# Order of the expert-weight requests and a rebuilt opening in a one-core decoder layer

### Which function is being tuned?

```python
def rms_norm(x, g):
    return x * rsqrt(mean(x * x) + 1e-6) * g

z = rms_norm(x, norm_mix) @ w_in                 # (256, 1024) @ (1024, 5120)
u_pool, u_lru, u_gelu, g_a, g_b = split(z, 5)
y_a = pool_mixer(u_pool) @ w_pool_proj
y_b = (rg_lru(conv(u_lru)) * gelu(u_gelu)) @ w_lru_proj
x = x + (sigmoid(g_a) * y_a + sigmoid(g_b) * y_b) @ w_mix_out
x = x + cross_attention(rms_norm(x, norm_xattn), rms_norm(mem, norm_mem))
xn = rms_norm(x, norm_moe)
gates, chosen = softmax_of_top4(xn @ w_router + b_router)     # 32 experts
for e in range(32):
    g, u = split(xn @ w_gate_up[e] + b_gate_up[e], 2)         # (1024, 2048)
    g, u = min(g, 7), clip(u, -7, 7)
    y = ((u + 1) * g * sigmoid(1.702 * g)) @ w_down[e] + b_down[e]
    x = x + gate[e] * y                                       # tokens that chose e
out = rms_norm(x, norm_final)
```

### What does the change do?

SyncE's loop over the experts is cut in two. Up to its step 14 it requests as before. Then gate-up 16 and 17 are requested with no down between them, and from there on down e is requested behind gate-up e + 1, without a wait of its own, to down 30; down 31 waits until down 29 is used. TensorE's step for expert 31 is written out: gate-up 31, the transposes, down 30, both halves of the output, down 31. ScalarE takes the sigmoid of the last expert ahead of the last row copy but one.

In the opening, only the identity part of the constants is loaded ahead, the rest behind the fourth weight chunk, and the gate-up biases after the first `lrux` unit. VectorE normalises x before it waits for the columns. The first weight chunk is split in two column halves, the activation's parts being made between them, and TensorE takes each half as it is there. TensorE runs 20 matmuls of 128x512 bf16 on zeros first.

```diff
@@ -293,6 +296,8 @@
                     sp.wait_ge(S[USED[n][0]], USED[n][1])
 
             for n in range(NDENSE):
+                if n == RAW:
+                    sp.dma_start(cst[:, P:], consts[:, P:]).then_inc(S["in_rest"], 16)
                 if n >= RAW:
                     slot_free(n - RAW)
                 sp.dma_start(raw[:, n % RAW, :], dense[n]).then_inc(loaded[n % RAW], 16)
@@ -334,15 +339,31 @@
                     for jj in range(DN_CHUNKS // 2):
                         used(r, 0, DN_CHUNKS + DN_CHUNKS * half + 2 * jj + 1)
                         load_down(r, 0, half, jj)
-                with sp.Fori(0, EXPERTS // 2 - 1) as i:
+
+                def next_gate_up(e):
+                    for kk in range(GU_CHUNKS // 2):
+                        used(r, e, 2 * kk + 1)
+                        load_gate_up(LATE[kk], e + 1, kk)
+
+                with sp.Fori(0, SHIFT) as i:
                     for half in range(2):
                         e = i * 2 + (1 + half)
-                        for kk in range(GU_CHUNKS // 2):
-                            used(r, e, 2 * kk + 1)
-                            load_gate_up(LATE[kk], e + 1, kk)
+                        next_gate_up(e)
                         for jj in range(DN_CHUNKS // 2):
                             used(r, e, GU_CHUNKS + 2 * jj + 1)
                             load_down(r, i + 1, half, jj)
+                next_gate_up(2 * SHIFT + 1)
+                next_gate_up(2 * SHIFT + 2)
+                for jj in range(DN_CHUNKS // 2):
+                    load_down(r, SHIFT + 1, 0, jj)
+                with sp.Fori(SHIFT + 1, EXPERTS // 2 - 1) as i:
+                    for half in range(2):
+                        next_gate_up(i * 2 + (1 + half))
+                        for jj in range(DN_CHUNKS // 2):
+                            load_down(r, i + half, 1 - half, jj)
+                for jj in range(DN_CHUNKS // 2):
+                    used(r, EXPERTS - 2, GU_CHUNKS + 2 * jj + 1)
+                    load_down(r, EXPERTS // 2 - 1, 1, jj)
                 with sp.If(r + 1 < n):
                     for kk in range(GU_CHUNKS // 2):
                         if 2 * kk < DN_CHUNKS:
@@ -361,6 +382,7 @@
 
         @block.gpsimd
         def _(pool):
+            pool.wait_ge(S["unit_done"], UNIT["lrux"] + 1)
             pool.dma_start(bgu_sb[:], bgu).then_inc(S["in_bgu"], 16)
             pool.wait_ge(S["yb_done"], 1)
             pool.dma_start(router_w, w_router.rearrange("(k p) e -> p k e", p=P)).then_inc(S["in_router"], 16)
@@ -377,7 +399,7 @@
 
         @block.scalar
         def _(act):
-            act.dma_start(cst[:], consts).then_inc(S["in_cst"], 16)
+            act.dma_start(cst[:, 0:P], consts[:, 0:P]).then_inc(S["in_cst"], 16)
             act.dma_start(col[:], cols).then_inc(S["in_cst"], 16)
 
             def square(i, src, junk, there):
@@ -439,9 +461,12 @@
                 fn(j, ps[:, u % 8, :])
 
             squares(0, res, xs_rows, lambda t: (in_x[t], 16))
-            weights_after("lrux", -3)
+            act.wait_ge(loaded[0], 16)
+            nc.scalar.activation(columns(whi[0])[0], columns(raw[:, 0, :])[0], ACT.Copy).then_inc(S["first_hi"], 1)
             act.wait_ge(S["in_cst"], 32)
             high_from_psum("xT", "h", "norm_mix")
+            nc.scalar.activation(columns(whi[0])[1], columns(raw[:, 0, :])[1], ACT.Copy).then_inc(S["dense_hi_ready"], 1)
+            next_split[0] = 1
             weights_after("lrux", -1)
             act.wait_ge(S["lam_abs"], 1)
             nc.scalar.activation(lam_y, lam_mag, ACT.Exp, scale=-1.0).then_inc(S["lam_exp"], 1)
@@ -602,8 +627,8 @@
                     rows_copied(r, e)
                     gate_sigmoid(r * EXPERTS + e)
                     rows_out(r, e, GU_CHUNKS)
+                gate_sigmoid((r + 1) * EXPERTS)
                 rows_copied(r, EXPERTS)
-                gate_sigmoid((r + 1) * EXPERTS)
                 rows_copied(r, EXPERTS + 1, DN_CHUNKS)
             act.preload_act_table(ACT.Sqrt)
 
@@ -695,18 +720,25 @@
             dve.sem_inc(S["out_done"], 1)
             dve.sem_inc(S["added"], 2)
             dve.sem_inc(S["x_ready"], 1)
+            V.memset(warm, 0.0).then_inc(S["warm_ready"], 1)
+            normalise(0, res, xs_rows)
             dve.wait_ge(S["in_cst"], 32)
             lam0 = col[:, COL["lru_lambda"]:COL["lru_lambda"] + KT]
             link(V.scalar_tensor_tensor(lam_mag, lam0, -1.0, lam0, ALU.mult, ALU.max))
             dve.sem_inc(S["lam_abs"], 1)
+            for h, (high, low, there) in enumerate((("first_hi", "first_lo", 1), ("dense_hi_ready", "dense_lo_ready", 1))):
+                if h:
+                    low_from_psum("xT", "h", "norm_mix")
+                dve.wait_ge(S[high], there)
+                V.tensor_tensor(columns(wlo[0])[h], columns(raw[:, 0, :])[h], columns(whi[0])[h].bitcast(F32),
+                                ALU.subtract).then_inc(S[low], 1)
+            next_low[0] = 1
+            low_weights("lrux", 2)
             V.memset(u_pool[:, :, 0:PAD], 0.0).then_inc(S["pads_zero"], 1)
+            dve.wait_ge(S["in_rest"], 16)
             V.tensor_copy(mat16[:, :, :], cst[:, CONST["before"][0]:CONST["ones"][1]].rearrange(
                 "p (a b) -> p a b", a=2)).then_inc(S["dve_seq"], 1)
             seq[0] += 1
-            normalise(0, res, xs_rows)
-            low_weights("lrux", 0)
-            low_from_psum("xT", "h", "norm_mix")
-            low_weights("lrux", 2)
 
             dve.wait_ge(S["lam_exp"], 1)
             link(V.tensor_scalar(lam_s, lam_y, 2.0, None, ALU.add))
@@ -1096,9 +1128,16 @@
 
                 hi, lo = act_hi[operand], act_lo[operand]
                 for j in range(n_chunks):
-                    w_hi, w_lo = (w.rearrange("p (k n) -> p k n", n=2 * P) for w in parts(name, j))
+                    first = SPLIT_CHUNKS.index(DENSE[name] + j) == 0
+                    if first:
+                        pe.wait_ge(S["first_hi"], 1)
+                        pe.wait_ge(S["first_lo"], 1)
+                    w_hi, w_lo = (w.rearrange("p (k n) -> p k n", n=2 * P)
+                                  for w in ((whi[0][:, :], wlo[0][:, :]) if first else parts(name, j)))
                     b = begin(UNIT[name] + j)
                     for n in range(2):
+                        if first and n:
+                            parts(name, j)
                         cut = slice(n * P, (n + 1) * P)
                         for k in range(KT):
                             if j == 0 and n == 0:
@@ -1143,6 +1182,9 @@
                                                     act_f[:, 2 * h + k, :], start=k == 0, stop=k == 1)
                     last.then_inc(S["unit_done"], 1)
 
+            pe.wait_ge(S["warm_ready"], 1)
+            for _ in range(20):
+                nc.tensor.matmul(ps[:, 7, :], warm[:, 0:P], warm, start=True, stop=True)
             pe.wait_ge(S["in_cst"], 32)
             normed = lambda n: lambda t: (S["normed"], TT * n + t + 1)
             transposed("xT", xs_rows, normed(0))
@@ -1195,6 +1237,7 @@
             token_major("o", "attn")
             transposed("xnT", res, lambda t: (S["freed_dve"], evacuated(UNIT["o"] + 2 * t + 1)[1]))
 
+            pe.wait_ge(S["in_rest"], 16)
             pe.wait_ge(S["router_scaled"], 1)
             b = begin(UNIT["logitT"])
             for kk in range(2):
@@ -1305,9 +1348,8 @@
                 select(r, 1)
                 turn(r, 0)
 
-                def expert(r, i, half):
-
-                    e = i * 2 + (1 + half)
+                def gates(r, e):
+
                     input_ready(r, e)
                     for k in range(GU_CHUNKS):
                         if k == 2:
@@ -1318,6 +1360,11 @@
                             pe.wait_ge(S["up_biased"], r * EXPERTS + e)
                             output(r, e, 1)
                         gate_up(gate_slot(r, e, k), k)
+
+                def expert(r, i, half):
+
+                    e = i * 2 + (1 + half)
+                    gates(r, e)
                     select(r, e + 1)
                     pe.wait_ge(S["h_ready"], r * EXPERTS + e)
                     for j in range(DN_CHUNKS):
@@ -1330,11 +1377,17 @@
                     expert(r, i, 0)
                     expert(r, i, 1)
                 last_pair = EXPERTS // 2 - 1
-                expert(r, last_pair, 0)
+                gates(r, EXPERTS - 1)
+                pe.sem_inc(S["sel_done"], 1)
+                pe.wait_ge(S["added"], 2 * (r * BLOCKS + EXPERTS - 1) + 2)
+                turn(r, EXPERTS - 1)
+                pe.wait_ge(S["h_ready"], r * EXPERTS + EXPERTS - 1)
+                for j in range(DN_CHUNKS):
+                    down(r, last_pair, 0, j)
                 turn_weights(r, EXPERTS)
-                output(r, EXPERTS, 0)
                 pe.wait_ge(S["up_biased"], (r + 1) * EXPERTS)
-                output(r, EXPERTS, 1)
+                for t in range(TT):
+                    output(r, EXPERTS, t)
```

(5 more changed lines are left out.)

### What did one profiled run look like?

One profiled execution on the slowest core, in us unless ns is written; L12 is line 12 of the kernel. 1 busy time (PEld: TensorE's weight loads), 2 busy tenths in 40 slices (PEclk: granted clock), 3 DMA queues, 4 the chain that ended last, 5 costly groups with the idle time before them and its releaser, 6 DMA issues.

```text
span 1280.4 us, 18522 instructions
## 1 busy us (share of the span) xinstructions
PE 1182.2 (92%) x7523; PEld 611.8 (48%) x7523; DVE 481.1 (38%) x742; ACT 250.1 (20%) x352; POOL 5.5 (0%) x11
## 2 busy tenths in 40 slices
PE   6999999999799999999989899999999898999996
PEld 6999998998533333333333333333333333333332
DVE  6767867654423322222322222222223222222224
ACT  5438544534410000100010000001000100000001
POOL 0000100000000000000000000000000000000000
PEclk9999999999899999999999999999999999999999
DMA  8525645535999999999999999999999999999991
GB/s 315 198 103 198 244 160 205 190 133 186 406 427 429 427 428 430 427 428 430 426 428 431 427 428 430 428 426 430 429 426 429 429 426 430 429 426 430 429 426 81
DMA packets 36543, 461.27 MB, mean 360 GB/s; under 512 B 4240, under 2 KB 4256, under 8 KB 5408
## 3 DMA queue, kind: packets, MB, share of 16 engines
q1 hardware_dynamic: 36000, 459.82, 86.0%
q0 software_dynamic: 224, 0.54, 0.1%
q10 hardware_dynamic: 288, 0.46, 0.1%
HBM read 459.76 MB, written 1.05 MB: 360 GB/s over the span
## 4 chain that ended last, share of the span: by engine, by line
DMA 52%; PE 45%; ACT 1%; DVE 1%; issue 1%; SPq 0%; ACTq 0%; DVEq 0%
DMA late<-in_w_gate_up 52%; PE ps L1232 17%; PE ps L1107 5%; PE ps L1108 5%; PE ps L1109 5%; PE ps L1128 2%; PE ps L1127 2%; PE ps L1126 2%; PE ps L1142 2%; PE ps L1283 1%; PE ps L1257 1%; PE ps L1080 1%; DMA col<-in_cols 1%; PE ps L1192 1%; PE ps L1172 1%
## 5 line engine op out<-in xcount | busy, mean ns | idle before, releaser
L1232 PE MATMUL ps<-late,s 128*64 128x512 f32 x1128 | 514.1, 598 | 67.3 <-DMA late<-in_w_gate_up 66.2
L1233 PE MATMUL ps<-late,s 128*64 128x512 f32 x1128 | 514.1, 599 | 0.0
L1232 PEld LDWEIGHTS ps<-late,s 128*64 128x64 f32 x1128 | 143.2, 136 | 392.7 <-issue 252.8
L1001 DVE TENSOR_TENSOR res<-res,ps 128x1024 f32<-128x1024 f32 x66 | 80.6, 1221 | 251.2 <-PE ps L1283 251.2
L1107 PE MATMUL ps<-act_hi,whi 128*128 128x256 f32 x576 | 164.1, 285 | 2.9 <-issue 1.6
L1108 PE MATMUL ps<-act_lo,whi 128*128 128x256 f32 x576 | 163.3, 284 | 0.0
L1109 PE MATMUL ps<-act_hi,wlo 128*128 128x256 f32 x576 | 163.3, 283 | 0.0
L584 ACT ACTIVATE s<-ps 128x512 f32<-128x512 f32 x64 | 34.7, 595 | 569.6 <-PE ps L1233 569.6
L1233 PEld LDWEIGHTS ps<-late,s 128*64 128x64 f32 x1128 | 143.3, 136 | 0.0
L687 DVE TENSOR_TENSOR wlo<-raw,whi 128x2048 fp32r<-128x2048 f32 x48 | 109.6, 2289 | 53.2 <-ACT whi L420 53.1
L1233 PE MATMUL ps<-raw,s 128*64 128x512 f32 x272 | 123.9, 599 | 0.0
(11 more groups left out here) (172 smaller groups left out, 972.4 us busy)
## 6 DMA issues: line engine op xcount, KB each, us to landing
late<-in_w_gate_up SPq DMA_DIRECT2D x125, 2048.0 KB, 25.5
raw<-in_w_down SPq DMA_DIRECT2D x32, 2048.0 KB, 25.6
raw<-in_dense SPq DMA_DIRECT2D x51, 1024.0 KB, 4.8
late<-in_w_down SPq DMA_DIRECT2D x16, 2048.0 KB, 25.3
s<-in_w_down SPq DMA_DIRECT2D x16, 2048.0 KB, 25.3
raw<-in_w_gate_up SPq DMA_DIRECT2D x2, 2048.0 KB, 10.8
s<-in_w_gate_up SPq DMA_DIRECT2D x1, 2048.0 KB, 13.4
res<-in_x SPq DMA_DIRECT2D x2, 512.0 KB, 5.5
```

The costliest lines, as they stand in the source:

```text
L1001: V.tensor_tensor(res[:, t, :], res[:, t, :], ps[:, OUT_BANK[t]:OUT_BANK[t] + 2, :].rearrange("p b n -> p (b n)"), ALU.add)\
L1232: nc.tensor.matmul(ps[0:SLOTS, bank, :], x_tile, lower, start=start, stop=stop)
L1233: return nc.tensor.matmul(ps[SLOTS:P, bank, :], x_tile, upper, start=start, stop=stop)
```

### How fast was the old version?

| | before |
|---|---|
| median of 3 runs | 1285.36 us (1285.27 to 1286.96) |
| the profiled execution, its time | 1282.19 us |
| the profiled execution, its span | 1280.4 us |
| TensorE busy | 1182.2 us (92%) |
| VectorE busy | 481.1 us (38%) |
| ScalarE busy | 250.1 us (20%) |
| HBM read | 459.76 MB, 360 GB/s over the span |

### What did the forecast say?

The opening was taken as a chain through all engines, the expert stage as bound by transfers at 429 GB/s. End 11.8 plus start 2.5 gave 14.3 us less: 1271.0 us, range 1268.0 to 1275.5.

### What happened to the run time?

Run time went down by 1.0%.

| | before | after |
|---|---|---|
| median | 1285.32 us (1282.32 to 1286.96, 4 runs) | 1271.36 us (1270.9 to 1272.12, 4 runs) |
| ratio to before | | 0.9895, 95% interval 0.9883 to 0.9908 |
| the profiled execution, its time | 1282.19 us | 1271.19 us |
| the profiled execution, its span | 1280.4 us | 1269.2 us |
| TensorE busy | 1182.2 us (92%) | 1187.5 us (94%) |

The kernel is faster: 14.0 us between the medians. The two traced executions differ by less, 11.2 us of span, because the traced execution of before (1282.19 us) lies at the lower end of its range.

What follows compares the result with a forecast made beforehand.

Steps and rivals of the forecast that it cites:

- The end gains 11.8 us: End of the expert stage: gate-up 31 lands 9.8 us earlier, near 1234, and the end comes near 1268.6, 11.8 us less.
- The last pair starts at 1253.8, on its landing: Expert 31's last down pair: transfers land near 1253.6, TensorE starts it near 1253.8 instead of 1265.64; 14.8 us follow its start.
- The opening gains 2.5 us: Kernel start: first real product near 11.2 instead of 14.79; second column half waits about 1 us; first chunk done 2.5 us earlier.
- TensorE is full behind it and the stream follows its progress, so the shift reaches the end: After the opening: TensorE's progress releases the weight stream, so the opening's 2.5 us carries through to the kernel's end.
- Strongest way to slower: Expert stage: thinner queue, downs landing just before use; 1.5 us lost in each of 16 experts gives 1295 us; slower 0.04.

### Why was the prediction right, and where its steps were not?

**The main cause of the 14.0 us is the order of the weight requests at the end: about 9.5 us of them.** The last expert's code gives some 1.4 us more and the new opening 2.3 to 3.0 us. Before, the two downs of expert 30 were requested ahead of gate-up 31, and gate-up 31 landed last but two, at 1243.8; about 22 us of TensorE's work and short waits came between that landing and the last pair of down chunks. In the order of use gate-up 31 lands some 9.2 us earlier (1234.54 in the trace with the new order and opening), and only down work is left behind the landings. With the last expert's code as before and the new opening in both, the new order alone shortened the stretch from the first down request to the last pair of down chunks from 916.71 to 907.02 us, 9.7 us; with the last expert written out and the old opening in both, from 914.95 to 905.55, 9.4 us. With the new order and the written-out last expert, but the old opening, the kernel took 1273.65 us against 1285.23: ratio 0.9912.

The transfers swapped places as their requests did: the second down of expert 30, requested at 1209.76, landed 34.19 us later, the time of seven transfers of 4.9 us; before, downs took 25.3 to 25.6 us from request to landing at the median. By the Trainium skill, page "DMA: Bandwidth & Descriptors", section "Queues, rings and completion order", each DMA engine consumes its descriptors in ring order; the trace agrees, since the last down of expert 31, requested at 1218.32, landed 35.4 us later and so two transfers (9.8 us) behind that one.

Point by point:

- *The end gains 11.8 us because gate-up 31 and the downs of expert 30 trade places.* The size was nearly right: 10.8 us in the traces, about 11.3 by the ratio of the runs without the new opening. But the order makes only 9.4 to 9.7 us of it. The forecast gave the written-out last expert no term, and it is worth 1.44 us at the old order and 1.46 us at the new one. Some 1.3 us of that stand where ScalarE's sigmoid of expert 31 no longer comes ahead of the row copy and the output (2.5 us from the end of down 30 to the output, 1.2 us with it moved); no run moved the sigmoid alone. That the parts came out so near 11.8 is in part luck.
- *The last pair starts at 1253.8, on its landing.* It started at 1254.77. The last down landed near 1253.7 (requested at 1218.3, 35.4 us to its landing), but TensorE was still about 1 us behind, because I had left out the copies and transposes around the output: the output ended at 1250.8 where I had 1250, and the first down pair of expert 31 at 1254.4 where I had 1253.8. So the end is no longer bound by the last landing alone. What follows the start of the last pair took 14.4 us, where I had 14.8.
- *The opening gains 2.5 us.* In the traces TensorE is 2.2 us earlier after the first dense products (the same stretch of products begins at 82.18 and began at 84.37). I gave the first real product 11.2 and it came at 11.83, when the low part of the activation was made; the second column half of the weights waited 0.54 us, not 1.
- *TensorE is full behind it and the stream follows its progress, so the shift reaches the end.* In the traced pair this step failed. The expert stage began 2.1 us earlier (343.46 against 345.56), but its first five products ran at 1.2 GHz, 0.96 to 1.11 us long where 0.59 is usual, and the first down was requested at 349.21 against 349.25: the whole shift was gone. With 27 matmuls whose results nobody reads in TensorE's pauses at the router, the clock stayed at 2.4 GHz, the request came at 346.87, and the kernel took 1268.81 us instead of 1271.36. The forecast had no term for the clock. The Trainium skill, page "TensorE: Matmul & The Clock Gate", section "What's actually happening", says that the slow clock is the default and activity releases it; the traces agree, with a granted clock of 1.00 throughout where the pauses were filled and 0.50 for 6.8 us or more where they were not.
- *Over many executions the shift does reach the end.* The new opening alone took 1282.25 us against 1285.23 (10 and 19 runs; ratio 0.9979, interval 0.9966 to 0.9992), and on top of the new order and last expert it gave 2.3 us (1273.65 to 1271.36). The record of each execution has its mean granted clock, and it goes with what hid the gain in the traces: the traced execution of before had a mean clock of 0.996 and 6.8 us at the low clock at the router, that of the whole change 0.995 and 10.2 us, that of the new opening alone 0.994 and 10.2 us. At equal mean clock the new opening alone took 1280.04 and 1280.09 us against 1282.17 to 1284.10 at 0.996, and 1282.24 to 1282.46 against 1285.23 to 1286.42 at 0.993. One further part is seen in the traces: in two of three with the old opening the first products ran at a little over half their usual pace (one every 0.21 us, not 0.12) and TensorE was another 1.4 to 1.6 us late at the stretch that began at 84.37, while all five traces of the new opening agree within 0.2 us there. The granted clock reads 1.00 at those products, so what slowed them is not shown. The slower executions of before were not traced, so that they lost their time at the router too is inferred from their mean clock. That the forecast's 2.5 us, worked out from one of the faster executions, fits the medians is in part luck: it had neither the slow first products nor the clock at the router.
- *Strongest way to slower: the queue thins and downs arrive just before use.* It didn't happen. In the whole changed kernel TensorE waited 0.5 us ahead of its products on the downs in the `raw` places and 0.0 us ahead of those in `scores`; the other downs share a tile name with gate-up, and the waits of both together fell from 67.3 to 58.0 us. The stream moved 428 to 429 GB/s through the change of order.

### What carries over to other kernels?

In a stage bound by a stream of transfers the order of the last few requests sets how much computing is left behind the last landing: request in the order of use there, even if a longer lead is harmless before. It was worth 9.4 to 9.7 us here. Small work of another engine that stands ahead of the last consumer is no longer hidden at the end (some 1.3 us here). And a gain ahead of a pause has to be followed to the first request that depends on it, with the granted clock beside it: one traced pair hid over 2 us here, and while the medians and the executions of equal mean clock showed them.

### What did the runs show of the hardware?

TensorE's pause at the router took the clock down in every kernel that didn't fill it, but for different times. By the granted clock in stretches of half a microsecond it was at 1.2 GHz for about 6.8 us in the three traces with the old opening, about 10.2 us in those of the whole change and of the new opening alone, and about 13.6 us in two more: the whole change without its 20 matmuls on zeros, and the whole change with the last expert's code as before. In the last four it reached into the first products of the expert stage; in the first three it had ended before them. The kernel with the last expert's code as before runs the same program as the whole change up to there, with the same stretch of products beginning at 82.17 and 82.18 us and gathering at 339.71 and 339.76 us, and still met a different clock.

The 20 matmuls on zeros at the start changed nothing that these runs resolve (1271.73 us without, 1271.36 with them), while 27 matmuls of the same size at the router gave 2.5 us and the narrowest range of all kernels (1268.73 to 1269.18). The difference in the traces: at the router, work on the critical path (five products of the expert stage) had run at the low clock, whereas at the start only the transposes ran slower (3.65 us against 1.91), and they end before the first product can start.
